# A two-layer encoder with 32 experts: a fixed second block for the third expert, the list of extra blocks in the middle, and a new order of VectorE in local attention

## The chip, the cores and the metric

One NeuronCore of a Trainium2 chip. The metric is the device time of one execution in microseconds; lower is better. All data are float32 in device memory, and every execution streams the weights of both layers from there.

## The reference

For each of 2 layers, on a sequence of 256 tokens of width 1024: RMS norm; one projection into queries, keys, values and gates; differential attention with 4 heads over all tokens; windowed attention (|i-j| <= 128) with 8 query heads, 2 key heads and a sink; a gated merge, an output product and the residual add. Then

    x = x + HierMoE(RMSNorm(x))   (top-1 group of 4, then top-2 of 8 SwiGLU experts in the group)

and after both layers a last RMS norm. So 512 (token, expert) pairs are spread over 32 experts in each layer. On the reference's own inputs the tokens per expert of layer 0 are 8 6 13 9 17 18 28 23 12 22 12 10 10 6 17 13 17 11 19 30 18 24 12 17 22 16 30 7 12 19 16 18, those of layer 1 are 28 14 51 21 13 14 21 28 12 28 12 25 21 16 21 5 6 25 4 14 11 25 9 18 4 9 10 9 14 10 7 7.

## The kernel before

**Expert stage.** Each expert has a block of 32 slots. An expert's three matrices (gate, up, down; 2 MB each) are loaded into one of three places: two in `ring` (slots 0 to 2 and 3 to 5) and one in `late`. Expert e < LISTED = 29 uses place e % 3 (`place_of`, L71), the last three use places 0, 1, 2. `turn_of` (L75) says which turn of the place it is, for the semaphore counts. SyncE issues all weight loads in one fixed order (L577 to L641): `next_turn(e, before)` waits for expert `before`'s gate/up product, issues gate and up of e, waits for its down product, issues down. The first reload (expert 3, L602 to L607) is issued in halves, the first when half of expert 0's gate/up product is done.

Experts go in quads. `gather(q)` (L991) collects the tokens of a quad with one-hot `sel` matrices; `gather_first` (L980) does it for expert 0 alone, with h as the stationary operand and 32 moving columns, and ScalarE and VectorE copy one half of the result each (L1358, L1763). Per expert, TensorE forms gate/up (`expert_up`, L824: 32 matmuls of 256 columns, in four groups of 32 output partitions), ScalarE applies silu, VectorE multiplies and transposes (L1862, L1864), TensorE forms down (`expert_down`, L836: 16 matmuls), ScalarE and VectorE copy the result into `ys` (L1424, L1876). `combine(q)` (L1014) adds a finished quad back to the tokens, after the gate/up product of the next quad's first expert.

**More than 32 tokens.** An expert with more tokens gets further blocks of 32 through a list: VectorE counts (`list_overs`, L1783), and at expert LISTED all engines read the count and run `over_round` (L1064, L1374, L1801) that often. For each item SyncE loads the expert's matrices again, into `late`, after expert 26's down product (L612 to L617), and expert 31 is loaded into `late` only when the list is through (L621 to L641).

**Router.** After the output product's five pieces (`add_piece`, L1656, VectorE: residual add and h = x * gain), TensorE transposes h (`transposes`, L706), ScalarE copies the first and VectorE the second half of each tile into hT (`copy_hT`, L1178 and L1475), TensorE forms the logits. VectorE picks group and experts (`choose_group` L1674, `choose_experts` L1684) in short steps that each wait for the one before; TensorE ranks the tokens, VectorE writes `sel`.

**Local attention.** Eight items (`for i in range(ITEMS)`), the last four local (i >= DH = 4). Per item VectorE scales the exponentials (`weights`, L1507), splits a gate weight tile (`gate_lo_weights`, L1550), forms the next item's logits (`logits_out`, L1484), splits another tile, and at the end of the item waits for ScalarE's `ow_hi` (L1621) and for i = 5, 6 `od_hi` (L1627), and subtracts. TensorE per item: gate product of 24 matmuls, next scores, transposes of the weights (L791), gate product, attend. The merge products (L923 to L925) follow.

Of the kernel before, what the change touches and what calls it, by code (L numbers as in the profile page):

```python
# [64 lines left out]
LISTED = E - 3  # L65
# [4 lines left out]
def place_of(e):  # L70
    return e % PLACES if e < LISTED else e - LISTED  # L71


def turn_of(e):
    return e // PLACES if e < LISTED else LISTED // PLACES + (e < E - 1)  # L75

# [7 lines left out]
ROUNDS = S // SLOTS  # L84

# [37 lines left out]
T_GROUP = T_IOTA + S  # L123
T_LI = T_GROUP + E
T_OMLI = T_LI + DEPTH
T_W = T_OMLI + DEPTH

# [5 lines left out]
def shape_tables():  # L133
# [7 lines left out]
    t[:, T_GROUP:T_GROUP + E] = 1 + np.arange(E) // PER_GROUP  # L141
# [23 lines left out]
def build(nc, A, out):  # L165
    ds = bass.ds
    with ExitStack() as ctx:
# [45 lines left out]
        g_place = sb("g_place", [P, TT])  # L213
        e_top = sb("e_top", [P, TT, 8])
        e_at = sb("e_at", [P, TT, 8], U32)
        e_place = sb("e_place", [P, TT, 2])
# [83 lines left out]
        xg = (view("xg0", hT, 0, (KD, P)), view("xg1", late, UNIT // 2, (KD, P)))  # L300
        ys = view("ys", hT, D, (D,))
# [28 lines left out]
        iota = tab[:, T_IOTA:T_IOTA + S]  # L330

# [97 lines left out]
        first_act = sem("first_act")  # L429
# [19 lines left out]
        x_kept = sem("x_kept")  # L449
        over_pe = sem("over_pe")  # L450
# [58 lines left out]
        def _(sp):  # L509
# [35 lines left out]
            for l in range(DEPTH):  # L545
# [92 lines left out]
                for i in range(2):  # L638
                    expert(l, E - 1, i)
                sp.dma_start(late_down[:, 0:KF // 2, :], weights_of(l * E + E - 1, 2)[:, 0:KF // 2, :]).then_inc(last_down_in, 16)  # L640
                sp.dma_start(late_down[:, KF // 2:KF, :], weights_of(l * E + E - 1, 2)[:, KF // 2:KF, :]).then_inc(late_in[2], 16)  # L641
# [3 lines left out]
            for t in range(TT):  # L645
                for half in range(2):
                    c = slice(half * 512, half * 512 + 512)
                    sp.wait_ge(h_ready, DEPTH * (2 * TT) + 2 * t + half + 1)
                    sp.dma_start(out_v[:, t, c], h[:, t, c]).then_inc(y_out, 16)
# [4 lines left out]
        def _(pool):  # L654
# [25 lines left out]
            for l in range(DEPTH):  # L680

                pool.wait_ge(h_ready, l * (2 * TT) + 1)
# [12 lines left out]
        def _(pe):  # L695
# [10 lines left out]
            def transposes(l, norm, t):  # L706

                pe.wait_ge(h_ready, l * (2 * TT) + (norm * TT + t + 1))
                dst = (psT, psA) if norm == 0 else (psO, psS)
                dst = dst[t]  # L710
                for b in range(2):
                    for k in range(4):
# [3 lines left out]
            def hT_copied(l, t):  # L716
                pe.wait_ge(hT_act, l * TT + t + 1)
                pe.wait_ge(hT_dve, l * TT + t + 1)
# [129 lines left out]
            for l in range(DEPTH):  # L848
# [130 lines left out]

                def gather_first():  # L980
# [3 lines left out]
                    for k in range(KD):  # L984
                        for t in range(TT):
                            m = pe.matmul(psS[:, k // 4, k % 4 * P:k % 4 * P + SLOTS], h[:, t, k * P:(k + 1) * P],
                                          sel[:, t, 0, :], start=(t == 0), stop=(t == TT - 1))
                        if k % 4 == 3:
                            m.then_inc(first_psum, 1)
# [23 lines left out]
                def combine(q):  # L1013
# [8 lines left out]
                    for t in range(TT):  # L1022
                        for half in range(2):
                            pe.matmul((psA, psS)[t][:, half, :], wT[q % 2][:, t * P:(t + 1) * P],
                                      ys[:, half * 512:(half + 1) * 512], start=True, stop=True).then_inc(comb_done, 1)
# [67 lines left out]
                def listed_rounds():  # L1093
# [3 lines left out]
                    with pe.If(n_over > 0):  # L1097
                        pe.wait_ge(x_added, l * ADDS_LAYER + (QUADS - 1) * (2 * TT) + (ADDS_MIX + X_LOADED))
                        pe.wait_ge(wT_ready, l * QUADS + QUADS)
# [16 lines left out]
                for e in range(E):  # L1116
# [10 lines left out]
                    if e == 0:  # L1127
                        pe.wait_ge(first_act, l + 1)
                        second_half = (first_dve, l + 1)
# [3 lines left out]
                    if e >= 2:  # L1133
                        pe.wait_ge(ys_dve, n - 1)
                        pe.wait_ge(ys_act, n - 1)
                    if e == LISTED:
# [774 lines left out]
```

## Time and profile before

| | us |
|---|---|
| median of 3 runs | 1315.3 (1314.55 to 1315.99) |
| the profiled execution | 1314.64 |
| its span | 1312.7 |
| TensorE matmul busy | 974.4 (74%) |
| VectorE busy | 450.1 (34%) |
| ScalarE busy | 318.1 (24%) |
| mean granted clock | 0.896 |
| DMA, mean over the span | 361 GB/s, 473.49 MB |

The span is that of the instructions; the execution's own time stands 1.9 us above it. Busy shares are means over stages with different limits, so the slices and windows have to be read by stage. Times below are us from the start of the span.

### The profile page before, as it was taken

To read this page: it belongs to the slowest core of one execution; us is meant where nothing else is said; L and a number is where in the kernel's file an instruction comes from. 1 tells how busy PE (TensorE), PEld (TensorE's weight loads), DVE (VectorE), ACT (ScalarE), POOL (GpSimd) and SP (SyncE) were. 2 spreads that over 40 slices of the span, in tenths; PEclk is the share of its full clock that TensorE was granted. 3 is DMA by queue.
4 is the path that set the end of the run, shared out by engine and by line. 5 is a ranking of instruction groups with operands and counts; after the bars stand their busy time and mean duration, and the time that the engine had idled before them with its cause. 6 is when DMAs were issued, how large, how long until landed. Compare 5 with 4: busy or idle time off the path is not lost.

```text
span 1312.7 us, 22248 instructions
## 1 busy us (share of the span) xinstructions
PE 974.4 (74%) x9854; PEld 687.1 (52%) x9854; DVE 450.1 (34%) x914; ACT 318.1 (24%) x697; POOL 13.3 (1%) x27
## 2 busy tenths in 40 slices
PE   7999999756666656557799999986566555666576
PEld 6998886433333323233499889853243323333343
DVE  5588673311122111211256867532211111112211
ACT  5477532100000001000345864311000100010002
POOL 1100000000000000000100000000000000000000
PEclk9999999988888888788999999998888878788879
DMA  9943378999999999999995354699999999999995
GB/s 334 370 183 140 134 284 368 426 427 427 426 427 427 427 427 427 427 427 424 391 371 193 129 178 192 267 427 426 428 426 427 427 428 426 428 427 427 427 426 222
DMA packets 57348, 473.49 MB, mean 361 GB/s; under 512 B 4137, under 2 KB 6245, under 8 KB 31520
## 3 DMA queue, kind: packets, MB, share of 16 engines
q1 hardware_dynamic: 55664, 466.45, 86.1%
q0 software_dynamic: 1584, 5.55, 1.4%
q8 instruction: 82, 1.34, 0.4%
q14 instruction: 18, 0.15, 0.0%
HBM read 470.91 MB, written 1.07 MB: 360 GB/s over the span
## 4 chain that ended last, share of the span: by engine, by line
DMA 51%; PE 39%; DVE 4%; ACT 4%; issue 1%; SPq 1%; DVEq 0%; ACTq 0%
DMA ring<-in_w_exp_up_dram 47%; PE psT L830 11%; DMA late<-in_w_exp_up_dram 3%; PE psT L842 2%; PE psT L740 2%; PE psT L741 2%; PE psT L742 2%; PE psA L740 1%; PE psA L923 1%; ACT h L1191 1%; PE psA L741 1%; PE psA L742 1%; PE psA L924 1%; PE psA L925 1%; PE psS L1000 1%
## 5 line engine op out<-in xcount | busy, mean ns | idle before, releaser
L1862 DVE TENSOR_TENSOR late<-moe,psT 128x128 f32<-128x128 f32 x64 | 23.9, 374 | 526.5 <-ACT moe L1414 526.5
L830 PE MATMUL psT<-ring,late 128*32 128x256 f32 x1408 | 110.3, 478 | 83.2 <-DMA ring<-in_w_exp_up_dram 75.0
L830 PE MATMUL psT<-ring,hT 128*32 128x256 f32 x1408 | 108.1, 475 | 78.2 <-DMA ring<-in_w_exp_up_dram 78.2
L1414 ACT ACTIVATE moe<-psT 128x128 f32<-128x128 f32 x64 | 17.8, 278 | 541.1 <-PE psT L830 541.1
L830 PEld LDWEIGHTS psT<-ring,late 128*32 128x32 f32 x1408 | 60.6, 136 | 132.1 <-issue 119.1
L830 PEld LDWEIGHTS psT<-ring,hT 128*32 128x32 f32 x1408 | 59.9, 135 | 123.5 <-issue 109.9
L842 PE MATMUL psT<-ring,late 128*32 128x256 f32 x1408 | 85.1, 382 | 39.8 <-DVE late L1864 27.6
L1424 ACT ACTIVATE hT<-psT 32x256 f32<-32x256 f32 x124 | 46.3, 373 | 209.2 <-PE psT L842 208.5
L1876 DVE COPY hT<-psT 32x256 f32<-32x256 f32 x124 | 52.6, 424 | 116.8 <-PE psT L842 116.0
L842 PEld LDWEIGHTS psT<-ring,late 128*32 128x32 f32 x1408 | 43.1, 109 | 83.9 <-DVE late L1864 49.3
L830 PE MATMUL psT<-late 128*32 128x256 f32 x640 | 47.6, 463 | 43.7 <-DMA late<-in_w_exp_up_dram 43.7
L830 PE MATMUL psT<-late,hT 128*32 128x256 f32 x640 | 50.2, 483 | 39.8 <-DMA late<-in_w_exp_up_dram 39.8
L740 PE MATMUL psA<-hT_hi_r,gate_hi_r 128*128 128x256 f32 x256 | 75.9, 296 | 2.5 <-DVE ring_r L1554 1.1
L741 PE MATMUL psA<-hT_r,gate_hi_r 128*128 128x256 f32 x256 | 73.0, 285 | 0.0
L742 PE MATMUL psA<-hT_hi_r,ring_r 128*128 128x256 f32 x256 | 72.6, 284 | 0.0
L1000 PEld LDWEIGHTS psS<-moe,h 128*128 128x128 f32 x512 | 58.4, 192 | 6.6 <-issue 6.6
L1000 PE MATMUL psS<-moe,h 128*128 128x128 f32 (+1 forms) x512 | 61.4, 278 | 0.0
L830 PEld LDWEIGHTS psT<-late 128*32 128x32 f32 x640 | 26.9, 132 | 64.5 <-issue 57.9
L830 PEld LDWEIGHTS psT<-late,hT 128*32 128x32 f32 x640 | 27.1, 138 | 62.0 <-issue 55.6
L740 PE MATMUL psT<-hT_hi_r,w_hi_r 128*128 128x256 f32 x208 | 59.1, 284 | 0.0
L741 PE MATMUL psT<-hT_r,w_hi_r 128*128 128x256 f32 x208 | 58.9, 283 | 0.0
L842 PE MATMUL psT<-late 128*32 128x256 f32 x672 | 40.6, 382 | 19.7 <-DVE late L1864 17.3
(362 smaller groups left out, 1729.3 us busy)
## 6 DMA issues: line engine op xcount, KB each, us to landing
ring<-in_w_exp_down_dram SPq DMA_DIRECT2D x44, 2048.0 KB, 39.3
ring<-in_w_exp_gate_dram SPq DMA_DIRECT2D x42, 2048.0 KB, 33.4
ring<-in_w_exp_up_dram SPq DMA_DIRECT2D x42, 2048.0 KB, 37.9
late<-in_w_exp_up_dram SPq DMA_DIRECT2D x21, 2048.0 KB, 38.2
late<-in_w_exp_gate_dram SPq DMA_DIRECT2D x21, 2048.0 KB, 33.6
late<-in_w_exp_down_dram SPq DMA_DIRECT2D x19, 2048.0 KB, 40.2
ring<-in_w_in_dram SPq DMA_DIRECT2D x16, 2048.0 KB, 23.5
ring<-in_w_out_dram SPq DMA_DIRECT2D x4, 2048.0 KB, 8.9
```

Of the source, the lines that this page charges most:

```text
L740: pe.matmul(acc, hi[:, k, :], h_hi[:, k, :], start=(k == 0), stop=False)
L741: pe.matmul(acc, hi[:, k, :], h_lo[:, k, :], start=False, stop=False)
L742: i = pe.matmul(acc, lo[:, k, :], h_hi[:, k, :], start=False, stop=(k == KD - 1))
L830: m = pe.matmul(psT[SLOTS * g:SLOTS * (g + 1), b, 0:2 * P], x_cols(k), gu[:, :, k, g * P:(g + 1) * P], start=(k == 0), stop=(k == KD - 1))
L842: m = pe.matmul(psT[SLOTS * g:SLOTS * (g + 1), b, S:2 * S], hidT[:, SLOTS * j:SLOTS * (j + 1)], dn[:, j, g * S:(g + 1) * S], start=(j == 0 ...
L923: pe.matmul(acc, hi[:, b, k, :], o_hi[:, k, :], start=(k == 0), stop=False)
L924: pe.matmul(acc, hi[:, b, k, :], o_lo[:, k, :], start=False, stop=False)
L1000: m = pe.matmul(psS[:, k // 4, k % 4 * P + first * SLOTS:(k % 4 + 1) * P], h[:, t, k * P:(k + 1) * P], sel[:, t, first:QUAD, :].rearrange( ...
L1414: act.activation(sg[:, :], psT[:, e % 2, 0:P], ACT.Silu).then_inc(sg_ready, 1)
L1424: m = act.activation(ys[SLOTS * j:SLOTS * (j + 1), g * S:(g + 1) * S], psT[SLOTS * g:SLOTS * (g + 1), e % 2, S:2 * S], ACT.Copy)
L1862: dve.tensor_tensor(hid_rows, by_row(sg[:, :]), by_row(psT[:, e % 2, P:2 * P]), ALU.mult).then_inc(hid_ready, 1)
L1876: m = dve.tensor_copy(ys[SLOTS * j:SLOTS * (j + 1), g * S:(g + 1) * S], psT[SLOTS * g:SLOTS * (g + 1), e % 2, S:2 * S])
```

## The change

- LISTED is 17, so the list is handled at expert 17. `place_of` and `turn_of` follow: experts 17 to 31 use places (e - 17) % 3, and after the list the reloads go on through `next_turn` to expert 31.
- The third expert (TWICE = 2) of each layer always has a second block of its slots 33 to 64, on its loaded weights: a selection in VectorE, a second gather and a transpose of the weights after expert 1's gate/up product, a second gate/up and down product after its own, the result added in `combine(0)`. SyncE reloads its place when both blocks have read it. Its first extra block is struck off the list.
- `gather_first` has `sel` as the stationary operand, four groups of output partitions and 256 moving columns; VectorE transposes the result in 32x32 blocks.
- In local attention VectorE's subtractions `out_lo(i - 1)` stand after the next item's `weights` and gate split.
- Router: the copies of hT for the first tile are both on ScalarE; two short VectorE steps fewer per tile.
- The first norm of a layer is done and transposed in halves.

```diff
-LISTED = E - 3
+LISTED = 17
+LISTED_QUAD = LISTED // QUAD
 def place_of(e):
-    return e % PLACES if e < LISTED else e - LISTED
+    return (e if e < LISTED else e - LISTED) % PLACES
...
+TWICE = LATE
...
                 def next_turn(e, before):
                     sp.wait_ge(gu_done, l * E + before + 1)
+                    if before == TWICE:
+                        sp.wait_ge(twice_pe, l * 3 + 2)
                     expert(l, e, 0)
                     expert(l, e, 1)
                     sp.wait_ge(down_done, l * E + before + 1)
+                    if before == TWICE:
+                        sp.wait_ge(twice_pe, l * 3 + 3)
                     expert(l, e, 2)
...
-                for i in range(2):
-                    expert(l, E - 1, i)
...
+                for i in range(3):
+                    expert(l, LISTED + 2, i)
+                for e in range(LISTED + PLACES, E):
+                    if e < E - 1:
+                        next_turn(e, e - PLACES)
+                        continue
+                    sp.wait_ge(gu_done, l * E + e - PLACES + 1)
+                    for i in range(2):
+                        expert(l, e, i)
+                    sp.wait_ge(down_done, l * E + e - PLACES + 1)
...
                 def gather_first():
-                    for k in range(KD):
-                        for t in range(TT):
-                            m = pe.matmul(psS[:, k // 4, k % 4 * P:k % 4 * P + SLOTS], h[:, t, k * P:(k + 1) * P],
-                                          sel[:, t, 0, :], start=(t == 0), stop=(t == TT - 1))
+                    for t in range(TT):
+                        for g in range(4):
+                            m = pe.matmul(psS[SLOTS * g:SLOTS * (g + 1), 0, 0:KD * SLOTS], sel[:, t, 0, :], group_of(h[:, t, :], g),
+                                          start=(t == 0), stop=(t == TT - 1))
...
+                            if q == 0:
+                                m = pe.matmul(acc, o_wT[:, t * P:(t + 1) * P], o_ys[:, c], start=False, stop=True)
...
+                def second_block():
+                    pe.wait_ge(twice_act, l * 3 + 1)
+                    pe.wait_ge(twice_dve, l * 4 + 2)
+                    pe.wait_ge(ys_dve, l * E + TWICE)
+                    pe.wait_ge(ys_act, l * E + TWICE)
+                    expert_up(lambda k: o_xg[:, k, :], late_gu, (TWICE + 1) % 2).then_inc(twice_pe, 1)
+                    pe.wait_ge(twice_dve, l * 4 + 4)
+                    expert_down(late_down, (TWICE + 1) % 2).then_inc(twice_pe, 1)
...
                     if e == 0:
                         gather(0)
+                    if e == TWICE - 1:
+                        second_gather()
...
                     expert_down(dn, e % 2, (arrives[2], loaded) if e == E - 1 else None).then_inc(down_done, 1)
+                    if e == TWICE:
+                        second_block()
...
                 for i in range(ITEMS):
                     weights(l, i, st)
                     if i:
                         gate_lo_weights(2 * i + 1)
+                    if i > DH:
+                        out_lo(i - 1)
                     if i + 1 < ITEMS:
                         logits_out(l, i + 1, st)
                         gate_lo_weights(2 * i + 2)
...
-                    else:
-                        dve.wait_ge(ow_hi_ready, l * (ITEMS - DH) + (i - DH + 1))
-                        dve.tensor_tensor(ow_lo_r[:, i - DH, :], psO[:, 0, 0:S], ow_hi_r[:, i - DH, :].bitcast(F32),
-                                          ALU.subtract).then_inc(o_ready, 1)
...
-                    st.then(dve.tensor_scalar(masked[:, t, :], tab[:, T_GROUP:T_GROUP + E], g_place[:, t:t + 1], NEG,
-                                              ALU.not_equal, ALU.mult))
-                    st.then_alone(dve.tensor_tensor(masked[:, t, :], masked[:, t, :], lg[:, t, RG:RW], ALU.add))
+                    st.then_alone(dve.scalar_tensor_tensor(
+                        masked[:, t, :].rearrange(by_group, g=GROUPS), g_other[:, t, :].unsqueeze(2).broadcast_to((P, GROUPS, PER_GROUP)),
+                        NEG, lg[:, t, RG:RW].rearrange(by_group, g=GROUPS), ALU.mult, ALU.add))
...
-                    st.then(dve.tensor_scalar(e_place[:, t, :], e_at[:, t, 0:2], 1.0, None, ALU.add))
...
                 def gathered_first():
-                    dve.wait_ge(first_psum, l * 2 + 2)
-                    dve.tensor_copy(xg[0][:, 4:8, 0:SLOTS],
-                                    psS[:, 1, :].rearrange("p (k s) -> p k s", k=4)[:, :, 0:SLOTS]).then_inc(first_dve, 1)
+                    dve.wait_ge(first_psum, l + 1)
+                    dve.transpose(first_xg[:, :, :].rearrange("p k s -> p (k s)"), psS[:, 0, 0:KD * SLOTS]).then_inc(first_dve, 1)
```

## Rows read from the trace of the kernel before

**Rows 1.** The page's slices, 40 of 32.8 us each: what the DMA engines moved.
```profile
GB/s 334 370 183 140 134 284 368 426 427 427 426 427 427 427 427 427 427 427 424 391 371 193 129 178 192 267 427 426 428 426 427 427 428 426 428 427 427 427 426 222
```
**Rows 2.** The chain of waits, end of layer 0: start, duration, what.
```profile
591.87 5.64 PE psT L830 x64
...
601.14 1.91 PE psT L842 x32
603.99 33.38 DMA late<-in_w_exp_up_dram
637.50 5.06 PE psT L830 x64
...
645.60 0.63 PE psA L700 x2
```
**Rows 3.** The chain of waits, end of layer 1.
```profile
1194.47 38.14 DMA ring<-in_w_exp_up_dram
...
1247.53 6.74 PE psS L1070 x32
...
1270.50 1.05 issue
...
1303.23 0.63 PE psA L700 x2
```
**Rows 4.** DMA issues of the page: count, size, median time to landing.
```profile
late<-in_w_exp_gate_dram SPq DMA_DIRECT2D x21, 2048.0 KB, 33.6
```
**Rows 5.** SyncE's timeline, first reloads of layer 0.
```profile
207.60 0.33 SPq L607 DMA_DIRECT2D ring<-in_w_exp_gate_dram  x1
...
218.60 0.33 SPq L538 DMA_DIRECT2D ring<-in_w_exp_gate_dram  x1
...
225.14 0.33 SPq L535 DMA_DIRECT2D late<-in_w_exp_gate_dram  x1
```
**Rows 6.** SyncE's timeline, first reload of layer 1.
```profile
847.52 0.33 SPq L607 DMA_DIRECT2D ring<-in_w_exp_gate_dram  x1
```
**Rows 7.** Windows of 2 us: busy PE, PEld, DVE, ACT, POOL, then clock, DMA share, GB/s.
```profile
204.00:206.00 2.00, 2.00 (x24) 1.85 (x26) 0.29 (x2) 1.49 (x2) 0.00 (x0) 1.00 0.27 115
206.00:208.00 2.00, 2.00 (x44) 1.17 (x36) 1.79 (x11) 0.00 (x0) 0.00 (x0) 1.00 0.00 0
208.00:210.00 2.00, 2.00 (x31) 1.32 (x24) 0.43 (x2) 0.28 (x1) 0.00 (x0) 1.00 0.73 160
```
**Rows 8.** ScalarE's and VectorE's timeline, local attention, layer 0; in brackets idle time before.
```profile
121.78 0.47 ACT L1196 ACTIVATE sinkexp<-nmx,sinks 128x2 f32<-128x2 f32 x2
...
123.76 0.42 DVE L1622 TENSOR_TENSOR ow_lo_r<-psO,ow_hi_r 128x256 fp32r<-128x256 f32 x1 [1.82 <-ACT ow_hi_r L1317]
...
125.25 1.23 DVE L1524 TENSOR_TENSOR h<-h,rec 128x1024 f32<-128x1024 f32 x1
```
**Rows 9.** TensorE, local attention, layer 0: one group (busy, mean ns, idle before), one timeline row.
```profile
L791 PE MATMUL psT<-tab,h 128*128 128x128 f32 x35 | 4.9, 279 | 3.4 <-DVE h L1524 3.4
...
137.23 1.09 PE L791 MATMUL psT<-tab,h 128*128 128x128 f32 x8 [2.05 <-DVE h L1524]
```
**Rows 10.** Windows of 2 us behind the longest gap, and one of the merge.
```profile
138.00:140.00 2.00, 1.96 (x11) 1.72 (x10) 0.32 (x1) 1.64 (x2) 0.00 (x0) 0.64 0.00 0
140.00:142.00 2.00, 2.00 (x11) 2.00 (x11) 1.64 (x2) 1.28 (x2) 0.00 (x0) 0.51 0.00 0
...
148.00:150.00 2.00, 2.00 (x19) 2.00 (x19) 1.48 (x3) 1.37 (x2) 0.00 (x0) 1.00 1.00 426
```
**Rows 11.** Timeline of all engines from the router to expert 0, layer 0.
```profile
199.86 0.17 DVE L1691 TENSOR_SCALAR e_place<-e_at 128x2 f32<-128x2 uint32 x1
...
202.02 3.65 PE L986 MATMUL psS<-moe,h 128*128 128x32 f32 x32
...
210.06 0.31 DVE L1864 STREAM_TRANSPOSE late<-late 128x128 f32<-128x128 f32 x1
```
**Rows 12.** Window at expert 0's first product in layer 1.
```profile
846.00:848.00 2.00, 2.00 (x24) 1.04 (x20) 0.87 (x4) 0.00 (x0) 0.00 (x0) 0.50 0.04 8
```

More of the change, by code:

```diff
@@ L330, in build @@
         iota = tab[:, T_IOTA:T_IOTA + S]
+        order = tab[:, T_ORD:T_ORD + E]
         hot = view("hot", late, 3 * UNIT, (REL,), rows=BUCKETS + 1)
@@ L637, in _ @@
                     sp.nop()
[L638 to L641 removed]
+                for i in range(3):
[8 more added lines that the diff above has]
+                    sp.wait_ge(down_done, l * E + e - PLACES + 1)
+                    for half, landed in ((0, last_down_in), (1, late_in[2])):
+                        j = slice(half * KF // 2, (half + 1) * KF // 2)
+                        sp.dma_start(late_down[:, j, :], weights_of(l * E + e, 2)[:, j, :]).then_inc(landed, 16)
             sp.wait_ge(gain_free, DEPTH * 2)
@@ L1426, in _ @@
                     m.then_inc(ys_act, 1)
+                    if e == TWICE:
+                        b = (TWICE + 1) % 2
+                        act.wait_ge(twice_pe, l * 3 + 2)
+                        act.activation(sg[:, :], psT[:, b, 0:P], ACT.Silu).then_inc(twice_act, 1)
+                        act.wait_ge(twice_pe, l * 3 + 3)
+                        for g in range(4):
+                            m = act.activation(o_ys[:, g * S:(g + 1) * S], psT[SLOTS * g:SLOTS * (g + 1), b, S:2 * S], ACT.Copy)
+                        m.then_inc(twice_act, 1)
                     if e == E - 2:
@@ L1699, in choose_experts @@
                         m.then_inc(gap_ready, 1)
-                for i in range(3):
-                    if i == 2:
-                        copy_hT(l, 0)
-                    add_piece(i)
-                for i in range(3, ADDS_MIX):
+                for i in range(ADDS_MIX):
                     add_piece(i)
@@ L1708, in _ @@
                 choose_group(0)
-                copy_hT(l, 1)
+                copy_hT(l)
                 dve.sem_inc(gain_free, 2)
@@ L1788, in list_overs @@
                                               iota[0:1, SLOTS - 1:S - 1:SLOTS].unsqueeze(2).broadcast_to(levels), ALU.is_gt))
+                    st.then(dve.memset(more[:, 0, TWICE:TWICE + 1], 0.0))
                     flat = more.rearrange("p r e -> p (r e)")
@@ L1855, in _ @@
                 select_weights(0)
+                for t in range(TT):
+                    dve.tensor_scalar(o_sel[:, t, :], iota[:, SLOTS:2 * SLOTS], rank[:, t, TWICE:TWICE + 1], None, ALU.is_equal)
+                for t in range(TT):
+                    m = dve.tensor_scalar(o_wsel[:, t, :], iota[:, SLOTS:2 * SLOTS], rank[:, t, TWICE:TWICE + 1],
+                                          wgt[:, t, TWICE:TWICE + 1], ALU.is_equal, ALU.mult)
+                m.then_inc(twice_dve, 1)
                 for e in range(E):
```

130 lines of the change are left out of this document (80 added, 50 removed).

## Prediction

> **What bounds the kernel now.** I read the page's slices first. From about 230 to 600 us, and again from 860 us almost to the end, the DMA engines move 426 to 428 GB/s in nearly every slice [rows 1]: the expert stages are bound by the weight stream. One expert is 6.29 MB, so 6.29 / 0.427 = 14.7 us. Between these stretches slices fall as low as 129 GB/s; there the chain of waits runs over TensorE, VectorE and ScalarE, and every microsecond saved starts the stream earlier.
>
> The chain of waits shows where a layer ends. In layer 0 the last expert's up matrix lands at 603.99 + 33.38 = 637.4, TensorE starts that block at 637.50 and is done with it at 645.60 [rows 2]. In layer 1 the last block is done at 1303.23, and ahead of it is work that layer 0 lacks: the listed extra block, which begins with a gather at 1247.53 and lets TensorE go on only at 1270.50 + 1.05 = 1271.55 [rows 3]. The issues agree: the late place is loaded 21 times [rows 4], 10 turns per layer and one extra.
>
> The stream starts with the first reload, issued when half of expert 0's first product is done: 207.60 in layer 0, 847.52 in layer 1 [rows 5, 6]. Before it the DMA runs dry: 115 GB/s in 204:206 (half a microsecond of work), nothing in 206:208, 160 GB/s in 208:210 [rows 7]. So this issue, not the transfers before it, sets the stream.
>
> **The change, part by part. 1, the extra block.** The reference's router puts 51 tokens on expert 2 of layer 1 and never over 30 on any other, so the only listed block is the third expert's second one. With it done on the loaded weights and struck off the list, 6.29 MB and the listed round go. I cost it by copying the end of layer 0. In layer 1 expert 28's up matrix lands at 1194.47 + 38.14 = 1232.6, ahead of the extra load; in layer 0 its product starts at 591.87, and the last up matrix lands 45.5 us later [rows 2, 3]. So layer 1's last one would land at 1278.1, and with 645.60 - 637.4 = 8.2 the last block ends at 1286.3 in place of 1303.23: 16.9 us. Bounds: 14.7 (the load alone) and 17.7 (layer 0's 438.0 us from first reload to end, laid on 847.52, give 1285.5).
>
> **2, the second block, now in both layers.** From gate to gate two experts' issues are 225.14 - 218.60 = 6.54 us apart [rows 5]: that is what one more block costs TensorE, product, silu, transpose, product. The second gather is 16 instructions of 256 columns, half of a down product's 32 in 1.91 us [rows 2]: 1.0 us, mostly inside the wait for the transposed hidden rows. Combining the first quad doubles four products of 512 columns: 591.87 + 5.64 to 601.14 is 3.6 us for four [rows 2], so 3.6 more. None of this is on the stream's path while loads are queued. Counted from the first reload, expert 5's gate is now issued at 225.14 - 207.60 = 17.5 and moves to 24.1, or 24.4 with what shows of the gather. Experts 3 and 4 keep the DMA busy until 1.6 + 2 x 14.7 = 31.0 (1.6 is the time from an issue to its first bytes, by 207.60 and the rate in 208:210), so it must be out by 29.4. 5 us remain. All later issues move by 7 to 11 us against needs that lie 14.7 further each. ScalarE's copies of the second result lie beside gather 1. Cost taken: 0. Without that cover it costs up to 7.5 per layer, 15 in all; nothing is removed, so it can't gain.
>
> **3, the list in the middle.** After expert 14's down product SyncE reads the count, jumps, and reloads the late place only behind experts 17 and 18, that is after expert 16. Two places rotate meanwhile: expert 17's gate goes out after expert 15's product, 5.6 us after the weights landed (as 591.87's duration in the stream [rows 2]), while expert 16 streams for 14.7. Spare: 14.7 - 5.6 - 1.6 = 7.5 us. Expert 19 follows in the burst behind expert 18. Cost 0. What covers it is expert 16's load; without it that turn would wait about 7. The last expert's gate and up now go out at 597.5 rather than 604, behind full queues: 0.
> A jump has a price, too: at the end of the listed round TensorE shows 1.05 us of issue time [rows 3]. One or two of these fit into the 7.5, so the sum holds 0. The Trainium skill (Runtime: NRT & Kernel Launch, Instruction fetch mechanics) says that a taken branch to a target outside the fetched pages forces a fetch before execution goes on, which speaks against a jump among working turns.
>
> **4, VectorE's order in local attention.** VectorE waits 1.82 us for ScalarE's ow_hi, subtracts, and only at 125.25 scales the next item's weights, though their exponentials were ready at 121.78 + 0.47 = 122.3 [rows 8]. TensorE idles for these weights 3.4 us in the layer, 2.05 of them before the last item [rows 9]. Behind that gap the granted clock is 0.64 and 0.51, near the lower level of 1.2 GHz, and 22 matmuls take 3.96 us where the merge runs 19 in 2 us at 1.00 [rows 10]: 3.96 - 2.32 = 1.6 us lost. With the weights first they are ready some 2.5 us earlier, and the subtraction (0.42) lies beside a gate product. Layer 1 has the same gaps and the same slow product. Gain (3.4 + 1.6) x 2 = 10.0. Bounds: 0, if the later subtraction or another wait takes its place; 10.5 above, as little other idle time stands there. I take 10.0: the merge behind it is TensorE without a gap, so all of it passes on.
>
> **5, router and first gather.** The steps left out count only in the last tile: one of 0.17 [rows 11], 0.20 with its wait, and a masking step of about 0.25. Moving the copy of hT to ScalarE lets the residual pieces through earlier, but TensorE is in a router product then; I estimate 0.35. The first gather takes 3.65 for 32 instructions [rows 11]; the new form, 16 of 256 columns in four column groups, 1.0. Then VectorE transposes 128x256: a 128x128 transpose takes 0.31 [rows 11], so 0.31 to 0.62, I take 0.45, and 0.1 between engines; the old first product began as the gather ended. Gain 3.65 - 1.55 = 2.1, in all 2.9 per layer, 5.8. Bounds per layer 1.5 (the gather twice as slow) and 3.2. The reload then goes out at 204.7, about when the old transfers end (204.5): it still sets the stream. The added selections for the second block wait with VectorE for expert 0's product: 0. The first norm in halves: TensorE is in its warming products until then, 0, between +0.2 and -0.5.
>
> **6, the clock in layer 1.** In 846:848 the clock is 0.50 and TensorE does 24 instructions of expert 0's first product [rows 12]; in layer 0 it did 44 in 206:208 [rows 7]. That is 20 / 22 = 0.9 us at this place, and as much in the rest of the product. It may go or stay: I take 1, bounds 0 and 2.
>
> **Sum.** 16.9 + 10.0 + 5.8 + 1 = 33.7 us. The profiled execution took 1314.64 with a span of 1312.7, so 1280.9; the median of the runs, 1315.3, stands 0.7 above it, hence **1281.6 us**.
>
> **Rivals.**
> A, local attention gives nothing: TensorE waits for o_ready or for the dense transposes instead, which need a subtraction that now comes later. For it: VectorE's 1.82 us are a wait for ScalarE. Against: the next attend is a whole item later. 1291.6. Chance 0.12.
> B, the second block delays the stream. It decides once expert 5's gate goes out later than 29.4. For it: four more waits across three engines. Against: 5 us to spare. At 4 us per layer 1289.6. Chance 0.12.
> C, the jump in the middle stalls SyncE and TensorE. At 1.05 us each [rows 3], one to two per layer in the path, 2 to 4 us in all: 1284.6. For it: the jump now stands among working turns, which is what the page Runtime: NRT & Kernel Launch of the Trainium skill speaks against. Against: the spare 7.5 us. Chance 0.07.
> D, the extra load remains, if the excess tokens sit elsewhere: the stream keeps 14.7 us, 1296.3. Against: the count of 51. Chance 0.02.
> E, slower than before. From the list on only one load is ever in flight, and each of 15 turns per layer pays an issue's 1.6 us to first bytes: 48 us, 1329.6. It decides at 33.7 / 30 = 1.1 us per turn. For it: three places shrink to two for one turn. Against: a turn's work, under 12 us even with a combination, is below 14.7, and SyncE is free to issue. Chance 0.03.
>
> **Numbers.** The sum has 0.64. Its own spread is 1277 (the upper bounds and the clock) to 1286. To leave out no more than 2 in 10 the range takes in B and most of C: **1277 to 1290**. A difference under 0.2% (2.6 us) can't be told from none by these measurements. Faster 0.96, same 0.01, slower 0.03.
>
> **What would show it.** Right: 20 late gate loads; no listed round; the gaps before the weight turns gone and the clock 1.00 behind them; first reload of layer 0 near 199.7 (207.6 - 5.0 - 2.9), of layer 1 near 831 (847.5 - 7.9 - 7.9 - 1); about 427 GB/s in every slice from there, also around experts 5 and 17 to 19; the last product of layer 1 starting on a transfer. Wrong: a slice of the stream below 420 GB/s, TensorE waiting for the later subtraction, or a transpose of the first gather over 1 us.

## The result, and the profile after

The changed kernel takes 1276.24 us (median of 4 executions, 1275.25 to 1280.80) against 1314.94 beside it: ratio 0.9704, 95% interval 0.9687 to 0.9722. The forecast was 1281.6, with a range of 1277 to 1290: the change gave more than forecast, and the median lies 0.8 us under the range. The profiled execution took 1280.8, the value of the sum for a profiled execution (1280.9); the median lies 4.6 us lower. The experiments had to explain that gap.

The page of after, what the DMA engines moved in 40 slices of 32.0 us, and its row of issues for the late place:

```profile
GB/s 330 369 212 141 141 311 395 428 425 429 426 428 426 425 428 426 429 425 429 400 371 260 124 185 146 332 416 426 427 427 427 428 426 427 427 427 427 427 426 234
...
late<-in_w_exp_gate_dram SPq DMA_DIRECT2D x20, 2048.0 KB, 32.8
```

The stream is as full as before [rows 1] and one load of three matrices shorter [rows 4]. The 416 is the slice in which layer 1's stream starts (831 to 863 us). SyncE's timeline of after, the first reload of each layer and expert 5's gate:

```profile
198.78 0.33 SPq L624 DMA_DIRECT2D ring<-in_w_exp_gate_dram  x1
...
222.95 0.33 SPq L548 DMA_DIRECT2D late<-in_w_exp_gate_dram  x1
...
830.54 0.33 SPq L624 DMA_DIRECT2D ring<-in_w_exp_gate_dram  x1
```

The first reloads leave at 198.78 and 830.54 (forecast 199.7 and 831; before 207.60 and 847.52 [rows 5, 6]). Expert 5's gate leaves 24.2 us behind the first reload (forecast 24.1 to 24.4). The windows behind the longest gap of before [rows 10] are now:

```profile
138.00:140.00 2.00, 2.00 (x19) 2.00 (x19) 0.57 (x2) 2.00 (x4) 0.00 (x0) 1.00 1.13 281
140.00:142.00 2.00, 2.00 (x19) 2.00 (x19) 1.16 (x3) 0.96 (x2) 0.00 (x0) 1.00 0.99 383
```

TensorE does 19 matmuls in each where it did 11, at clock 1.00 instead of 0.64 and 0.51. It is further on by then, in the merge; the stretch that followed the gap, from the last item's transposes to its attend product, now takes 3.80 us (132.79 to 136.59) and took 5.70 (137.23 to 142.93). The first gather in the timeline of all engines:

```profile
195.14 1.07 PE L1017 MATMUL psS<-h,moe 128*32 128x256 f32 x16
196.28 0.45 DVE L1829 STREAM_TRANSPOSE late<-psS 128x256 f32<-128x256 f32 x1 [1.40 <-PE psS L1017]
```

The gather takes 1.07 and its transpose 0.45, and expert 0's product starts at 196.78: 1.64 us from gather to product, where 1.55 were forecast and the old gather took 3.65 [rows 11]. So far the waits went as forecast, and the first reload came 0.9 us earlier than the sum had it. The surprise is at the end of each layer. The chain of waits of after, both ends:

```profile
591.19 37.30 DMA late<-in_w_exp_up_dram
628.63 6.38 PE psT L857 x64
636.11 1.93 PE psT L869 x32
...
1222.68 37.34 DMA late<-in_w_exp_up_dram
1260.16 6.34 PE psT L857 x64
1267.61 1.93 PE psT L869 x32
```

Each last product starts on a transfer, as forecast, but takes 6.34 and 6.30 us by TensorE's timeline, against 5.02 and 3.66 before. Windows of 2 us there, busy PE, PEld, DVE, ACT, POOL, then clock, DMA share and GB/s:

```profile
1256.00:1258.00 2.00, 1.15 (x3) 0.19 (x1) 0.00 (x0) 0.00 (x0) 0.00 (x0) 1.00 0.99 416
1258.00:1260.00 2.00, 0.00 (x0) 0.00 (x0) 0.00 (x0) 0.00 (x0) 0.00 (x0) 0.69 0.85 352
1260.00:1262.00 2.00, 1.84 (x20) 1.07 (x24) 0.00 (x0) 0.00 (x0) 0.00 (x0) 0.50 0.58 244
1262.00:1264.00 2.00, 2.00 (x25) 1.00 (x21) 0.00 (x0) 0.00 (x0) 0.00 (x0) 0.50 0.51 207
```

TensorE idles 3.0 us for the matrix, its granted clock falls to 0.50 (1.2 GHz), and the whole product runs at that.

**The ledger.** Each execution divides at the two first reloads. "Higher clock" is e10 below (span 1273.5), where both last products run at 2.4 GHz.

| stretch of the span | before | after, profiled | after, higher clock | gain forecast | gain, profiled | gain, higher clock |
|---|---|---|---|---|---|---|
| start to first reload, layer 0 | 207.60 | 198.78 | 198.71 | 5.0 + 2.9 = 7.9 | 8.8 | 8.9 |
| to first reload, layer 1 | 639.92 | 631.76 | 629.06 | 7.9 + 1 = 8.9 | 8.2 | 10.9 |
| to the end | 465.2 | 448.5 | 445.7 | 16.9 | 16.7 | 19.5 |
| sum | 1312.7 | 1279.0 | 1273.5 | 33.7 | 33.7 | 39.2 |

So the match of the profiled execution is a coincidence. The terms were too small by 5.5 us, and two products at the lower clock, 2.7 us each, which no term held, took it back in that one execution. Of the 5.5, 1.4 stand in the second stretch and are no gain of the change: the last product of layer 0 took 5.02 us in the trace of before, partly at the lower clock, and 3.66 in e10.

### The profile page after: what moved, and what is told of

The parts are those of the page before. It is cut to its first block, busy times and chain, and to the rows that moved or that the text cites. A ratio compares the mean times of both kernels' runs of the same rounds, so it can differ in the third digit from the quotient of the medians.

```text
span 1279.0 us, 22353 instructions
## 1 busy us (share of the span) xinstructions
PE 963.8 (75%) x9928; PEld 673.1 (53%) x9928; DVE 448.1 (35%) x914; ACT 320.5 (25%) x702; POOL 13.4 (1%) x27
## 3 DMA queue, kind: packets, MB, share of 16 engines
HBM read 464.62 MB, written 1.07 MB: 364 GB/s over the span
## 4 chain that ended last, share of the span: by engine, by line
DMA 53%; PE 41%; ACT 2%; DVE 2%; SPq 1%; issue 1%; DVEq 0%
DMA late<-in_w_exp_up_dram 29%; DMA ring<-in_w_exp_up_dram 23%; PE psT L857 11%; PE psT L869 2%; PE psA L767 2%; PE psT L767 2%; PE psT L768 2%; PE psT L769 2%; PE psA L768 2%; PE psA L769 2%; PE psA L950 1%; PE psA L951 1%; PE psA L952 1%; PE psS L1030 1%; PE psS L806 1%; PE psO L726 1%
## 5 line engine op out<-in xcount | busy, mean ns | idle before, releaser
L857 PE MATMUL psT<-ring,hT 128*32 128x256 f32 x1280 | 103.4, 494 | 93.7 <-DMA ring<-in_w_exp_up_dram 82.5
L857 PEld LDWEIGHTS psT<-ring,hT 128*32 128x32 f32 x1280 | 54.3, 141 | 141.4 <-issue 129.4
L857 PEld LDWEIGHTS psT<-ring,late 128*32 128x32 f32 x1536 | 64.4, 128 | 111.3 <-issue 92.8
L857 PE MATMUL psT<-late 128*32 128x256 f32 x640 | 56.5, 529 | 44.9 <-DMA late<-in_w_exp_up_dram 44.9
L869 PEld LDWEIGHTS psT<-ring,late 128*32 128x32 f32 x1408 | 42.4, 109 | 81.3 <-DVE late L1933 51.7
L857 PE MATMUL psT<-late,hT 128*32 128x256 f32 x640 | 42.1, 422 | 30.4 <-DMA late<-in_w_exp_up_dram 30.4
L869 PE MATMUL psT<-late 128*32 128x256 f32 x704 | 42.5, 382 | 21.0 <-DVE late L1933 13.8
L769 PE MATMUL psT<-hT_hi_r,ring_r 128*128 128x256 f32 x192 | 54.3, 283 | 0.0
## 6 DMA issues: line engine op xcount, KB each, us to landing
late<-in_w_exp_gate_dram SPq DMA_DIRECT2D x20, 2048.0 KB, 32.8
```

Of the source, the lines that this page charges most:

```text
L769: i = pe.matmul(acc, lo[:, k, :], h_hi[:, k, :], start=False, stop=(k == KD - 1))
L857: m = pe.matmul(psT[SLOTS * g:SLOTS * (g + 1), b, 0:2 * P], x_cols(k), gu[:, :, k, g * P:(g + 1) * P], start=(k == 0), stop=(k == KD - 1))
L869: m = pe.matmul(psT[SLOTS * g:SLOTS * (g + 1), b, S:2 * S], hidT[:, SLOTS * j:SLOTS * (j + 1)], dn[:, j, g * S:(g + 1) * S], start=(j == 0 ...
```

## The experiments

e2 to e8 have, beside their own edit, six "warming" matmuls that keep TensorE busy ahead of the last product (e2's edit), so that its clock doesn't blur them. These matmuls are added work; no kernel leaves work out.

### The clock at the last products: e1, e2, e10, e11, e12

e1, e11 and e12 are the changed kernel, unaltered. e2 adds, and e10 adds with 3 in place of 6:

```diff
                     if e == E - 1:
                         combine_three()
+                        keep_warm(psA[:, 1, :], 6)
```

> The changed kernel once more, unaltered, to see why its profiled execution took 1280.8 us and three others 1275.3 to 1277.0. Theory (tail clock): in the profiled execution the last expert's product ran at the lower clock in both layers (6.3 us instead of 3.7); a faster execution shows it at the higher clock in one or both, so executions differ by steps of about 2.6 us: between 1275 and 1281, and this profile, if its time is below 1278, has a last product of 3.7 us in at least one layer. Rival: the difference lies in the start of a stream or in the DMA rate; then the last products take 6.3 us again and the first reloads (198.8 and 830.5) or the stretch from there to the last landing (429.6 us) differ by 2 us or more.

> The changed kernel with six warming matmuls (2.8 us) in TensorE's idle time before the last expert's product of each layer, all else the same. Tail clock: both last products take 3.7 us instead of up to 6.3 in every execution; median 1275 us, against the changed kernel's own on the same chip 0 to 3 us faster, and the spread of its runs under 2 us. Rival (the spread comes from elsewhere): median as the changed kernel's within 0.5 us, spread still about 5 us.

> Three warming matmuls (1.4 us) before the last expert's product instead of the six of e2, which in layer 0 ended about 1 us after the weights had landed. Tail clock: granted clock 1.00 at the last products of both layers, 3.7 us each, and no product later than its landing: 1 us faster than e2 and 1 to 2 us faster than the changed kernel in this call. Rival: three are too few, the clock falls as in the changed kernel and the time is the same as its.

> The changed kernel again, for the same call and a third profile of it. By the two so far an execution takes 1275.4 us plus 2.7 for each layer whose last product runs at the lower clock plus what the first reload of layer 0 is later than 198.8. This profile's time should follow within 0.7 us from what its trace shows at these three places. Rival: it does not, and another place varies.

> A fourth profile of the changed kernel, read as the one before: 1275.4 us plus 2.7 for each last product at the lower clock plus the lateness of the first reload against 198.8, within 0.7 us.

TensorE's timeline, last product of each layer (in brackets the idle time before it, and what ended it), in e1, then e11, e12, e2 and e10:

```profile
630.00 6.34 PE L857 MATMUL psT<-late 128*32 128x256 f32 x64 [3.00 <-DMA late<-in_w_exp_up_dram]
...
1261.88 3.66 PE L857 MATMUL psT<-late 128*32 128x256 f32 x64 [3.02 <-DMA late<-in_w_exp_up_dram]
```
```profile
629.98 3.66 PE L857 MATMUL psT<-late 128*32 128x256 f32 x64 [1.41 <-DMA late<-in_w_exp_up_dram]
...
1258.98 3.66 PE L857 MATMUL psT<-late 128*32 128x256 f32 x64 [3.01 <-DMA late<-in_w_exp_up_dram]
```
```profile
628.63 3.66 PE L857 MATMUL psT<-late 128*32 128x256 f32 x64 [3.01 <-DMA late<-in_w_exp_up_dram]
...
1257.44 5.35 PE L857 MATMUL psT<-late 128*32 128x256 f32 x64 [3.01 <-DMA late<-in_w_exp_up_dram]
```
```profile
631.03 3.66 PE L857 MATMUL psT<-late 128*32 128x256 f32 x64
...
1259.69 3.66 PE L857 MATMUL psT<-late 128*32 128x256 f32 x64 [0.44 <-DMA late<-in_w_exp_up_dram]
```
```profile
628.60 3.66 PE L857 MATMUL psT<-late 128*32 128x256 f32 x64
...
1257.28 3.66 PE L857 MATMUL psT<-late 128*32 128x256 f32 x64 [1.70 <-DMA late<-in_w_exp_up_dram]
```

The same code behind the same 3.0 us of idling takes 6.34, 5.35 or 3.66 us from one execution to the next. (Layer 0 of e11 idled only 1.41: there the product before, expert 30's, took 5.35, and its delay vanished in the wait.) Each layer's clock differs by chance, a draw of its own, and what it costs appears whole in the ledger's stretch: first reload to first reload is 631.76 and 631.75 with a slow product in layer 0 (after, e1), 629.03 and 629.04 with a fast one (e11, e12). With three or six warming matmuls the profiles show 3.66 throughout. The rule in the expectations of e11 and e12, with 1.7 for a product of 5.35, gives 1276.8 and 1277.1 us; their profiled executions took 1277.06 and 1277.14.

The medians: e1 1277.05 (1276.77 to 1279.91), e11 1278.66 (1275.50 to 1280.26), e12 a single 1277.14, e2 1277.83 (1275.70 to 1278.35), e10 1276.76 (1275.39 to 1277.16). e2's six matmuls overran the wait of layer 0: its product starts at 631.03 with no wait for the transfer, 1.0 us later from the first reload than e11's (430.8 against 429.8), so its expected median of 1275 was missed, and so were the gain over e1 beside it (e2 is 0.8 slower) and the spread under 2 us (2.7). e10's three fit, and it beats e11, its neighbour on one chip, by 1.9 us; the ratios to before, 0.9700 (0.9687 to 0.9713) and 0.9715 (0.9700 to 0.9731), overlap.

The first reload of layer 0 has two values as well, 198.8 (after, e12, e10) and 200.2 (e1, e11, e2). The windows at the first projection, e1 and then e12, whose column before the DMA share is the clock:

```profile
14.00:16.00 2.00, 2.00 (x12) 2.00 (x12) 2.00 (x3) 0.66 (x1) 0.00 (x0) 0.57 1.05 385
16.00:18.00 2.00, 2.00 (x12) 2.00 (x12) 0.33 (x1) 0.88 (x1) 0.22 (x1) 0.58 1.06 389
```
```profile
14.00:16.00 2.00, 2.00 (x17) 2.00 (x18) 2.00 (x4) 0.83 (x1) 0.00 (x0) 1.00 1.06 391
16.00:18.00 2.00, 2.00 (x19) 2.00 (x18) 0.50 (x1) 0.72 (x1) 0.07 (x1) 1.00 1.04 384
```

Behind a wait of 2.1 us the projection starts at the lower clock in one and the higher in the other: 1.4 us. All five profiles with 200.1 to 200.3 have it low there, the nine with 198.7 to 198.9 high. When two kernels are compared by one trace each, this has to be taken out first.

### VectorE's order in local attention: e3, e15

e3 is e2 with the old order in the changed kernel; e15 is the kernel before with the new order alone.

```diff
                     if i:
                         gate_lo_weights(2 * i + 1)
-                    if i > DH:
-                        out_lo(i - 1)
...
-                out_lo(ITEMS - 1)
+                    else:
+                        out_lo(i)
```

> e2 with the old order of VectorE in local attention, that one part undone. By my forecast 10.0 us slower than e2 (3.4 us of waits and 1.6 us of low clock per layer), by what the two profiles show up to 6.1 us per layer from the start to the last residual piece, so 12. Rival A (the order gives nothing): within 1 us of e2. Second rival (only the waits count, the clock does not come back): 7 us slower.

> The kernel before with VectorE's new order in local attention alone. Forecast (1.7 waits and 0.8 clock per gap pair, 5.0 per layer): 10.0 us faster. Theory from e3's profile, with the first projection at the same clock in both: 6.0 per layer, 12.0 in all; first reload of layer 0 at 201.6 (with the higher clock at the start) and 633.9 us from there to that of layer 1. Rival: the rest of the gain needs the other edits, then 10.0 or less.

e3 takes 1287.42 (1287.11 to 1288.44), 9.6 over e2. Its trace starts at the higher clock and e2's at the lower: 204.82 to the first reload against 198.7 of e10, 6.1; then 636.03 against e2's 630.04, 6.0. So 12.1 at equal clocks, by one trace each, where the medians show 9.6; 1.4 of the difference is e2's lower clock at the start, the rest has no trace. e15 gains 9.3 by its median (1305.72; ratio 0.9923, 0.9907 to 0.9938, which allows 8.2 to 12.2), so its median decides nothing between the two expectations. Its trace does. The first merge matmul starts at 137.67, before's at 143.94, and expert 0's first product, in e15 and then in before, at:

```profile
199.35 5.35 PE L830 MATMUL psT<-ring,hT 128*32 128x256 f32 x64
```
```profile
205.60 3.66 PE L830 MATMUL psT<-ring,hT 128*32 128x256 f32 x64
```

Both are 6.3 us earlier: the whole gain of layer 0 reaches this product. The reload that it releases leaves only 5.1 earlier, at 202.49, since the product itself now runs partly at the lower clock (granted clock 0.68 over it, 1.00 in before). From the last product of layer 0 to expert 0's first product of layer 1, e15 takes 201.31 and before 206.94, 5.6 less although e15's last product is 0.3 slower (5.35): 6.0 at equal clocks. So the new order alone gives 12.2 too, with no other edit. The listed round takes 2.9 back: from the first reload of layer 1 to the end e15 takes 468.1 and before 465.2, and the round's product and addition take 5.93 and 6.47 us where before has 4.92 and 4.49.

Why 6 and not 5.0 per layer: e3's timeline of TensorE has the wait and what follows.

```profile
115.61 1.09 PE L818 MATMUL psT<-tab,h 128*128 128x128 f32 x8 [0.39 <-DVE h L1587]
119.76 1.08 PE L837 MATMUL psO<-late,wv 128*64 128x256 f32 x8
...
137.00 1.09 PE L818 MATMUL psT<-tab,h 128*128 128x128 f32 x8 [2.05 <-DVE h L1587]
...
142.69 1.08 PE L837 MATMUL psO<-late,wv 128*64 128x256 f32 x8
```

From transposes to attend e3 takes 4.15 us behind the wait of 0.39 (4.16 behind the one of 0.97) and 5.69 behind that of 2.05; without a wait the same two stages take 3.85 and 3.80 (e10, 115.22 to 119.07; after, 132.79 to 136.59). So a wait costs some 0.3 more than its bracket says, and behind the long one the lower clock adds 1.6: 3.4 + 3 x 0.3 + 1.6 = 5.9.

### The first gather: e4

e4 is e2 with the old first gather and its two copies.

```diff
-                    for t in range(TT):
-                        for g in range(4):
-                            m = pe.matmul(psS[SLOTS * g:SLOTS * (g + 1), 0, 0:KD * SLOTS], sel[:, t, 0, :], group_of(h[:, t, :], g),
...
+                    for k in range(KD):
+                        for t in range(TT):
+                            m = pe.matmul(psS[:, k // 4, k % 4 * P:k % 4 * P + SLOTS], h[:, t, k * P:(k + 1) * P],
...
```

> e2 with the old first gather (h stationary, 32 moving columns, halves copied by ScalarE and VectorE), that part alone undone. Forecast: 2.1 us per layer, 4.2 us slower than e2. Rival: the stream hides it, as the transfers of experts 1 and 2 end at about 198 us, so it is worth under 1 us per layer.

1281.24 (1280.46 to 1282.36), 3.4 over e2, 4.2 expected. The start's draw is in this too: e4's trace has 200.69 to the first reload with the higher clock, 1.9 to 2.0 more than e10. In layer 1 TensorE's timeline of e4 shows a second cost:

```profile
826.10 4.02 PE L1018 MATMUL psS<-moe,h 128*128 128x32 f32 x32
830.05 4.91 PE L858 MATMUL psT<-ring,hT 128*32 128x256 f32 x64
```

Behind the old gather the product runs at a partly lower clock, 4.91 for 3.66, as in before (5.35). Over the two layers of the three traces with the old gather this product is slow in three of six: layer 1 of before and of e4, layer 0 of e15 (5.35). With the new gather it took 3.66 in all 30, two layers in each of 15 traces. So the clock that step 6 put by itself goes with the gather's form, and with the old form it is a draw.

### The list in the middle, and the second block: e5, e6, e7, e8

e5 puts the list back to the end, e6 takes the fixed second block out and leaves expert 2's excess to the list in the middle; e7 and e8 put 8 and 20 matmuls, 3.8 and 9.4 us, ahead of the second block.

```diff
-LISTED = 17
+LISTED = E - 3
```
```diff
-                    if e == TWICE - 1:
-                        second_gather()
...
-                    if e == TWICE:
-                        second_block()
```
```diff
                 def second_block():
+                    keep_warm(psA[:, 1, :], 20)
                     pe.wait_ge(twice_act, l * 3 + 1)
```

> e2 with the list at expert 29 again and the old loading of expert 31 behind it; the fixed second block stays and the list is empty. My forecast puts the list in the middle at 0, so this is within 1 us of e2. Rival C (a jump among working turns costs 1 to 2 us per layer): 2 to 4 us faster than e2. Rival E (two places in the middle leave the stream dry): over 10 us faster.

> e2 without the fixed second block; the 51 tokens are served by the list again, now at expert 17 of layer 1, with their own load of 6.29 MB. Forecast: the stream of layer 1 is 14.7 us longer and layer 0 unchanged, so 14.7 us slower than e2 and the rest of the 16.9 us term was work at the end that the middle hides. Rival: the listed round in the middle also stalls the stream, 17 to 25 us slower. Rival B (the second block delays the stream by some us): under 13 us slower.

> e2 with 8 warming matmuls (3.8 us of TensorE) ahead of the second block in both layers: expert 5's gate goes out near 28 us after the first reload instead of 24.2. The forecast's spare time is 5 us, so the time is that of e2 within 1 us and the stream shows no dip. Rival B (no time to spare): 3.8 us per layer, 7.6 us slower.

> e2 with 20 warming matmuls (9.4 us) ahead of the second block. Expert 5's gate goes out near 33.6 us after the first reload, 4.2 us past the 29.4 at which the queue was computed to run dry: 4 to 5 us per layer, 8 to 9 us slower than e2, with a dip of the DMA rate near 29 to 33 us after the first reload. If the spare time is really over 9 us: no change. If there is none: 19 us slower.

e5 takes 1276.77 (1275.90 to 1277.62), and e7, beside it on one chip and with the list in the middle, 1276.57: the jump in the middle costs nothing, which ends rivals C and E. The Trainium skill (Runtime: NRT & Kernel Launch, Instruction fetch mechanics) has a taken branch wait for a fetch when its target isn't in the fetched pages; whatever this one waits lies inside the spare time. e6 takes 1292.14 (1290.10 to 1293.63), 15.4 over e5; first reload of layer 1 to the end is 461.6 against e7's 446.0, 15.6. That is the extra load's 14.7, as forecast, and about one more.

e7 takes 1276.57 (1275.41 to 1278.03): expert 5's gate leaves 28.0 us behind the first reload, the last product still starts 429.6 and 429.7 behind it, so 3.8 us of delay are free and rival B is out. e8 takes 1283.15 (1282.65 to 1284.87), 6.6 over e7, where 8 to 9 were expected. SyncE's timeline of e8, then its windows behind:

```profile
198.94 0.33 SPq L624 DMA_DIRECT2D ring<-in_w_exp_gate_dram  x1
...
232.08 0.33 SPq L548 DMA_DIRECT2D late<-in_w_exp_gate_dram  x1
```
```profile
228.00:230.00 2.00, 2.00 (x34) 1.07 (x36) 0.00 (x0) 0.00 (x0) 0.00 (x0) 1.00 0.94 401
230.00:232.00 2.00, 1.96 (x39) 0.91 (x28) 0.00 (x0) 0.00 (x0) 0.00 (x0) 1.00 0.14 57
232.00:234.00 2.00, 0.89 (x17) 0.55 (x20) 0.69 (x2) 0.28 (x1) 0.00 (x0) 1.00 0.68 139
```

Expert 5's gate now leaves 33.1 us behind the first reload, 3.7 past the 29.4 that the prediction gave as the last moment. The DMA runs dry at 230, and from first reload to last product the layers take 433.1 and 433.7 where after takes 429.9 and 429.6: 3.3 and 4.0 lost, 7.3 in all, for 2 x 3.7. The last moment of 29.4, and with it the spare 5 us, was right within 0.5.

### The size of the block's term: e9, e16

e9 is the changed kernel without the fixed second block and with the list at the end, as before (e5's and e6's edits together, no warming). e16 is e9 with the warming of e10 and of e13.

> The changed kernel with the expert stage of before: no fixed second block, list at expert 29 and the extra load there; attention, router, first gather and norms stay as changed. It prices my first term alone, against the changed kernel in the same call. Forecast: 16.9 us slower. Theory (that term was short by the tail's clock, as I copied a last block of layer 0 that ran partly at the lower clock): 18 to 19 us slower. Rival (the term was right, the 5 us lie in attention and router): 16 to 17 us slower.

> e9 (without the fixed second block, list at the end) with the first projection and the last products warmed. Theory: e9's two groups (1293.3 and 1300) differ by the clock in places that e9 has besides these, or by these: if by these, all executions lie near 1293.3 and the block and the list are worth 1293.3 - 1275.5 = 17.8 us; if by others, of which the listed block with its waits is the nearest, executions near 1300 remain. Then the 7 us lie outside the three places.

e9 takes 1299.29 (1293.25 to 1301.20), 20.6 over e11, the changed kernel on the same chip: more than the forecast's 16.9 and the theory's 18 to 19. e16 takes 1296.16 (1294.48 to 1298.74). Both spread widely. TensorE's timeline of the listed round and what follows, e9's and e16's:

```profile
1235.12 4.99 PE L846 MATMUL psT<-late,kdup 128*32 128x256 f32 x64 [0.81 <-ACT wv L1417]
...
1244.95 4.42 PE L1129 MATMUL psA<-gain_ffn,wv 32*128 32x512 f32 x8 [1.75 <-ACT gain_ffn L1422]
1251.10 5.53 PE L846 MATMUL psT<-ring,late 128*32 128x256 f32 x64 [1.74 <-DVE x L1858]
```
```profile
1234.94 6.58 PE L846 MATMUL psT<-late,kdup 128*32 128x256 f32 x64 [0.81 <-ACT wv L1420]
...
1246.35 5.81 PE L1131 MATMUL psA<-gain_ffn,wv 32*128 32x512 f32 x8 [1.75 <-ACT gain_ffn L1425]
1253.93 5.62 PE L846 MATMUL psT<-ring,late 128*32 128x256 f32 x64 [1.77 <-issue]
```

The listed round runs partly at the lower clock, for longer in one execution than in the other: a product of 4.99 in e9 (granted clock 0.72 over it) and 6.58 in e16 (0.55), an addition of 4.42 (0.85) and 5.81 (0.61). From layer 1's first reload to the end e9 takes 463.3 and e16 467.7, against e10's 445.7. But 1.3 of e16's is its own warming: with the list at the end, layer 1's last product doesn't wait for a transfer, and the three matmuls ahead of it only delay it (3.10 us from the start of the matmuls before them to the product, 1.81 in e9). So the term is worth 17.6 or 20.7. Warming the three other places didn't narrow e16 to 1293.3, as the first half of its expectation had it; the rest of what separates the two traces lies in the listed round, 23.90 and 27.00 us from the start of its gather to the start of the product behind it. The executions near 1300 of e9 have no trace, so that they are of this kind is argued, not shown.

### Is that all of the spread? e13, e14

e14 is e10 again; e13 adds to it:

```diff
+                if l == 0:
+                    keep_warm(psO[:, 0, :], 4)
                 pe.wait_ge(w_hi_ready, l * QKV_TILES + 1)
```

> e10 with four more warming matmuls in layer 0's wait of 2.1 us ahead of the first projection. Theory: the executions of the changed kernel differ by the clock in three places alone, each worth a fixed sum: the first projection (1.4 us, by the first reload at 198.8 or 200.2), and the last product of each layer (2.7 us each). With all three warmed every execution, timed ones too, should lie within 0.7 us of 1275.5, and the first reload at 198.8. Rival: the levels come from the transfers or elsewhere; then the timed executions keep two levels 1.4 us or more apart. If the warming overruns its wait, all lie up to 0.5 us later.

> e10 once more, beside e13 on one chip. Theory: the two last products run at the higher clock, the first projection does or doesn't, so two levels, 1275.5 and 1276.9, and none above 1277.5. Rival: levels of 1278 and above return, and e10's narrow spread was chance.

e13 takes 1275.89 (1275.32 to 1277.02; ratio 0.9707, 0.9694 to 0.9719), e14 1276.46 (1275.28 to 1277.12; 0.9708, 0.9695 to 0.9721). e14 stayed under 1277.5, as its theory had it, but not on its two levels alone: 1276.36 and 1276.46 lie between them. e13 missed: two of its five executions are still at 1276.9 and 1277.0. Its profile, at 1275.32, shows clock 1.00 at the first projection and 198.67 to the first reload; what the two others did isn't seen. e14's profile names a share of it. At 1276.36 it has the higher clock at all three places, yet from first reload to last product it takes 430.4 and 429.8 us where e13's takes 429.6 in both layers: 1.0 us that lies in the transfers, which is the rival of e13's expectation. So the large steps of the spread are settled, the last 1.7 us only in part.

Laid together, though across chips, 15 executions without warming (after, e1, e11, e12) lie from 1275.25 to 1280.80 with a median of 1277.06; 15 with three warming matmuls (e10, e13, e14) from 1275.28 to 1277.16 with 1276.46. The warmed tail is the best version found: 0.6 us by the median, 3.6 by the worst execution. Only the second stands out of the noise.

## Why the prediction fell short, point by point

The range's low end, 1277, was put together from the upper bounds of the terms, and the two largest of these, 17.7 and 10.5, were both too low.

1, the extra block: 16.9 forecast, 17.6 to 20.7 measured (e9, e16 against e10), 19.5 against the trace of before. **This is the step that failed most**: "with 645.60 - 637.4 = 8.2 the last block ends at 1286.3", and with it the upper bound of 17.7. The 8.2 were copied from a product of 5.02 us that ran partly at the lower clock; at the higher one it is 3.66 and the block 6.8, which is 1.4 more gain. Reaching the landing over expert 28's transfer gave 1278.1, while layer 0's 429.8 from first reload to landing give 1277.3: 0.8 more. About 0.4 is left. What the term is worth is itself a draw, as the round that goes runs partly at the lower clock: by the traces of before, e9, e15 and e16 (less its 1.3) the last stretch with the round takes 463.3 to 468.1.

2 and 3, second block and list: 0, as forecast (e7, e8, e5). Spare time computed from queued loads held to 0.5 us.

4, attention: 10.0 forecast, bound 10.5, about 12 measured (12.1 by e3's trace and 12.2 by e15's at equal clocks; 9.6 and 9.3 by the medians, which hold other draws too). "(3.4 + 1.6) x 2" lacked 0.3 us behind each of three waits; that little other idle time stands there was true and didn't bound the gain.

5, router and gather: 2.9 for layer 0, and 207.60 - 204.82 = 2.8 in e3. The gather alone gave 1.9 to 2.0 for 2.1 (e4). In layer 1 router and gather came to 2.4: from the last product of layer 0 to expert 0's first product e3 takes 203.14 us, which is 205.6 in before at equal clocks (206.94 less 1.36).

6, the clock at expert 0 in layer 1: 1 taken, 1.1 measured: from the product's start to the first reload before takes 3.08 us in layer 1 and 2.00 in layer 0. The place was right, though it goes with the gather's form. The same question wasn't asked of the last products, although the prediction had the last one starting on a transfer and quoted layer 0's, 5.06 behind such a wait. That is up to 2.7 us per layer that one execution has and the next hasn't; 1.4 of it in layer 0 of before, which the sum left in the changed kernel. The profiled one had both, 5.4 us, which is why it met the sum; the median one had less, and lay 4.6 lower.

Of the rivals, A is out (e3), B (e7, e8), C and E (e5), D (20 loads).

What stays open: what the transfers leave of the last 1.7 us of spread; the traces of e9's executions near 1300; and about 0.4 of the 19.5.

## What to carry to other kernels

Before a trace is copied into a sum, look up at which granted clock each copied row ran, and list the places where TensorE idles some two or three microseconds ahead of a product on the path: each may be a draw with a price (rows at both clocks give it), and belongs in the range where nothing behind it takes up the delay. Expert 30's product, behind 2.1 us of idling, took 5.35 in e11's layer 0 and 3.66 in e1's, and the last product started 429.8 and 429.9 us after the first reload. Compare two kernels by stretches between fixed events, such as the first reload, not by one total: here two errors of some 5.5 us cancelled to within 0.1. A few idle-time matmuls ahead of a product that a transfer releases kept its time the same in every trace here; they must be shorter than the wait (e2 lost 1.0 us by six), and where there is no wait they only cost (1.3 us in e16).

## What the hardware showed that wasn't expected

Behind the same 3.0 us of idling the granted clock was 0.50 for the whole product (6.34), for part of it (5.35) or not at all (3.66), in executions of one program. 2.1 us of idling sufficed for 0.57 in one execution and not in another. Behind 2.05 us in local attention it fell in both layers of both traces that have this wait (before, e3). The last product took 3.66 in all 22 cases of the 11 kernels that had warming matmuls ahead of it, and longer in 5 of the 9 that stood behind 3.0 us of idling without them (before, after, e1, e9, e11, e12). The Trainium skill (TensorE: Matmul & The Clock Gate, What's actually happening) says that the throttled state is the default and activity releases it; the traces agree as far as these counts go.

A wait costs more than its bracket: behind one of 0.39 us the next stage came another 0.30 later than without it (4.15 for 3.85), and behind one of 0.97 another 0.31, at clock 1.00 throughout.
